# Rotary queries of a latent attention: the swapped halves made by transfers instead of by a second product

## What was changed

The product with the swapped weights is left out. ScalarE copies the one product from the accumulator to memory (`scf(2 + pp)`), four transfers of 32 rows each swap the rows of 32 within each head into another buffer, and VectorE turns from the two buffers, in four steps (`lturn`: two multiplications, then two additions, per pair of heads) that are placed among later projection steps. Both `lr` come right after the first `lq`, and the table transfers (`tables`) move behind the first gate tile. The scores of B wait for the last addition.

```diff
-    lr = [[(0.86, 0.0, [("lr", l, n, pp)])] for pp in range(2)]
+    lr = [[(0.43, 0.6, [("lr", l, n, pp)])] for pp in range(2)]
+    lturn = [[free(("lturn", l, n, pp, i)) for i in range(2)] for pp in range(2)]
...
         two = va[0] + krt[0] + va[1] + krt[1] + norm + va[2] + va[3]
-        two += k[0] + ltr + k[1] + lq[0] + lq[1] + k[2] + lq[2] + lq[3] + k[3] + lr[0] + q[0] + q[1] + lr[1] + tables + q[2] + q[3]
-        two += g[0] + g[1] + g[2] + g[3]
+        two += k[0] + ltr + k[1] + lq[0] + lr[0] + lr[1] + k[2] + lq[1] + lq[2] + k[3] + lturn[0][0] + lq[3] + q[0]
+        two += lturn[0][1] + q[1] + lturn[1][0] + q[2] + lturn[1][1] + q[3] + g[0] + tables + g[1] + g[2] + g[3]
...
TensorE:
                 elif kind == "lr":
+                    bank = BANK[s]
+                    open_bank(bank)
                     pe.wait_ge(*C.at("wqr", l))
-                    for k2 in range(2):
-                        bank = BANK[s + (k2,)]
-                        open_bank(bank)
-                        a = k2 * 256 + pp * 128
-                        for kc in range(2):
-                            m = pe.matmul(PS[bank], wqr[:, kc, a:a + 128], CQN[kc], kc == 0, kc == 1)
-                        m.then_inc(*C.up("plat", *s, k2))
+                    for kc in range(2):
+                        m = pe.matmul(PS[bank], wqr[:, kc, pp * 128:(pp + 1) * 128], CQN[kc], kc == 0, kc == 1)
+                    m.then_inc(*C.up("plat", *s))
ScalarE:
+                elif kind == "lr":
+                    _, l, n, pp = s
+                    ac.wait_ge(*C.at("dproj", l, n, "ckt"))
+                    ac.wait_ge(*C.at("plat", *s))
+                    ac.act(scf(2 + pp), PS[BANK[s]], AF.Copy).then_inc(*C.up("aproj", l, n, "straight", pp))
SyncE:
+                elif kind == "lr":
+                    _, l, n, pp = s
+                    sp.wait_ge(*C.at("aproj", l, n, "straight", pp))
+                    for k in range(4):
+                        to, of = k * 32, (k ^ 1) * 32
+                        sp.dma(scf(4 + 3 * pp)[to:to + 32, :], scf(2 + pp)[of:of + 32, :]).then_inc(*C.landed(f"swap{pp}", l, n, k))
VectorE:
-                    for k2 in range(2):
-                        dv.wait_ge(*C.at("plat", *s, k2))
-                        dv.tt(scf(5 + k2), PS[BANK[s + (k2,)]], CS[:, k2, :], ALU.mult).then_inc(*C.up("dproj", l, n, "turn", pp, k2))
+                elif kind == "lturn":
+                    _, l, n, pp, part = s
+                    if part == 0:
+                        dv.wait_ge(*(C.at("dproj", l, n, "krt", 64) if pp == 0 else C.at("dproj", l, n, "qr", 0, 1)))
+                        dv.wait_ge(*C.at("aproj", l, n, "straight", pp))
+                        dv.tt(scf(5), scf(2 + pp), CS[:, 0, :], ALU.mult).then_inc(*C.up("dproj", l, n, "turn", pp, 0))
+                        dv.wait_ge(*C.at(f"swap{pp}", l, n, 3))
+                        dv.tt(scf(6), scf(4 + 3 * pp), CS[:, 1, :], ALU.mult).then_inc(*C.up("dproj", l, n, "turn", pp, 1))
+                        continue
                     dv.wait_ge(*C.at("dproj", l, n, "turn", pp, 1))
```

More of the change, by code:

```diff
@@ L266, in spend @@
             elif kind == "lr":
[L267 to L270, removed]
+                self.pe = max(self.pe, self.ring[self.turn % len(self.ring)]) + 0.43
+                self.take_ring(self.on_act(self.pe, 0.6))
+            elif kind == "lturn":
+                self.on_dve(0.0, 1.3)
             elif kind in ("krt", "xout"):
@@ L411, in project_steps @@
     if start:
-        two = va[0] + va[1] + norm + va[2] + va[3] + k[0] + ltr + k[1] + lq[0] + lq[1] + k[2] + lq[2] + lq[3] + z(T_KR) + krt[0] + krt[1]
-        two += k[3] + lr[0] + q[0] + q[1] + lr[1] + q[2] + q[3] + g[0] + g[1] + g[2] + g[3]
+        two = va[0] + va[1] + norm + va[2] + va[3] + k[0] + ltr + k[1] + lq[0] + lr[0] + lr[1] + k[2] + lq[1] + lq[2] + z(T_KR) + krt[0] + krt[1]
+        two += lq[3] + k[3] + lturn[0][0] + q[0] + lturn[0][1] + q[1] + lturn[1][0] + q[2] + lturn[1][1] + q[3] + g[0] + g[1] + g[2] + g[3]
     else:
         two = va[0] + krt[0] + va[1] + krt[1] + norm + va[2] + va[3]
-        two += k[0] + ltr + k[1] + lq[0] + lq[1] + k[2] + lq[2] + lq[3] + k[3] + lr[0] + q[0] + q[1] + lr[1] + tables + q[2] + q[3]
-        two += g[0] + g[1] + g[2] + g[3]
+        two += k[0] + ltr + k[1] + lq[0] + lr[0] + lr[1] + k[2] + lq[1] + lq[2] + k[3] + lturn[0][0] + lq[3] + q[0]
+        two += lturn[0][1] + q[1] + lturn[1][0] + q[2] + lturn[1][1] + q[3] + g[0] + tables + g[1] + g[2] + g[3]
     steps, cut = one + two, len(one)
@@ L421, in project_steps @@
         if start:
-            squares, sums, row, out = (end - 35, end - 26), (end - 30, end - 21), end - 18, (end - 13, end - 9)
+            squares, sums, row, out = (end - 37, end - 26), (end - 30, end - 21), end - 18, (end - 13, end - 9)
         else:
@@ L570, in banks @@
             take(s, 0, ROUND_BANKS)
-        elif kind in ("scores", "atail", "btail", "bmix", "lq", "ltr", "xsum"):
+        elif kind in ("scores", "atail", "btail", "bmix", "lq", "lr", "ltr", "xsum"):
             take(s, 3, SCORE_BANKS)
-        elif kind == "lr":
-            take(s + (0,), 3, SCORE_BANKS)
-            take(s + (1,), 3, SCORE_BANKS)
         elif kind in ("xrow", "lrow"):
@@ L636, in build_program @@
         wabs = SB("wabs", [128, 2, 512], BF16)
-        wqr = SB("wqr", [128, 2, 512], BF16)
+        wqr = SB("wqr", [128, 2, 256], BF16)
         wuv = SB("wuv", [128, 512], BF16)
@@ L843, in latent_scores @@
                 t, b = n % NSL, n % 2
+                pe.wait_ge(*C.at("dproj", l, n, "qr", 1, 1))
                 c0 = max(0, j - 4 * t) * 128
@@ L981, in tensor_program @@
                     _, l, n, pp = s
+                    bank = BANK[s]
+                    open_bank(bank)
                     pe.wait_ge(*C.at("wqr", l))
-                    for k2 in range(2):
-                        bank = BANK[s + (k2,)]
-                        open_bank(bank)
-                        a = k2 * 256 + pp * 128
-                        for kc in range(2):
-                            m = pe.matmul(PS[bank], wqr[:, kc, a:a + 128], CQN[kc], kc == 0, kc == 1)
-                        m.then_inc(*C.up("plat", *s, k2))
-                        free[bank] = [("dproj", l, n, "turn", pp, k2)]
+                    for kc in range(2):
+                        m = pe.matmul(PS[bank], wqr[:, kc, pp * 128:(pp + 1) * 128], CQN[kc], kc == 0, kc == 1)
+                    m.then_inc(*C.up("plat", *s))
+                    free[bank] = [("aproj", l, n, "straight", pp)]
                 elif kind == "scores":
@@ L1179, in scalar_program @@
                         i = tile - T_CQ
+                        if (l, n) != (0, 0):
+                            ac.wait_ge(*C.at("dproj", *slab_before(l, n), "turn", 1, 1))
                         ac.wait_ge(*C.at("pz", l, n, tile))
@@ L1442, in vector_program @@
                     dv.copy(QB[:, a:a + 512], PS[BANK[s]]).then_inc(*C.up("dproj", l, n, "qb", hh))
-                elif kind == "lr":
-                    _, l, n, pp = s
-                    dv.wait_ge(*(C.at("dproj", l, n, "krt", 64) if pp == 0 else C.at("dproj", l, n, "qr", 0, 1)))
-                    for k2 in range(2):
-                        dv.wait_ge(*C.at("plat", *s, k2))
-                        dv.tt(scf(5 + k2), PS[BANK[s + (k2,)]], CS[:, k2, :], ALU.mult).then_inc(*C.up("dproj", l, n, "turn", pp, k2))
+                elif kind == "lturn":
+                    _, l, n, pp, part = s
[6 more added lines that the diff above has]
+                        continue
                     dv.wait_ge(*C.at("dproj", l, n, "turn", pp, 1))
@@ L1582, in latent_weights @@
                 po.dma(uk, w_uk_d[l].rearrange("p h d -> p (h d)")).then_inc(*C.landed("uk", l))
-                po.dma(wqr[:, :, :], w_qr_d[l]).then_inc(*C.landed("wqr", l))
+                po.dma(wqr[:, :, :], w_qr_d[l, :, :, 0:256]).then_inc(*C.landed("wqr", l))
             rows_used = [None, None]
```

## What the kernel has to compute

```python
q = (rmsnorm(c_q, g_q) @ w_uq).reshape(B, S, B_HEADS, B_NOPE + B_ROPE)   # 4 heads, 128 + 64, rank 256
q_nope, q_rope = q[..., :B_NOPE], q[..., B_NOPE:]
q_rope = apply_rope(q_rope, cos, sin)
# apply_rope: halves x1, x2 of 32: [x1 * cos - x2 * sin, x2 * cos + x1 * sin]
s = einsum(qn, k_nope) + einsum(qr, k_rope)                              # then scale, mask, softmax, values
```

## The kernel as it stood

| | |
|---|---|
| median of 3 runs | 2049.71 us |
| profiled execution, its own time | 2049.84 us |
| its span (slowest of 8 cores) | 2048.3 us |
| TensorE busy | 1931.5 us, 94% |
| VectorE busy | 1257.0 us, 61% |
| ScalarE busy | 1225.5 us, 60% |
| chain that ended last | PE 77%, DVE 9%, ACT 6%, DMA 5% |

### Its profile

The page is one execution under the profiler, slowest core; times in us unless marked ns, Lnnn a source line. Parts: engine busy times, 40 slices in busy tenths (PEclk is TensorE's granted clock), DMA queues, the critical chain, the costliest instruction groups (busy, mean ns, idle before and its releaser), DMA issues.

```text
span 2048.3 us, 36935 instructions; the slowest of 8 cores (2033.6 to 2048.3 us)
## 1 busy us (share of the span) xinstructions
PE 1931.5 (94%) x14532; PEld 1043.2 (51%) x14532; DVE 1257.0 (61%) x2725; ACT 1225.5 (60%) x2333; POOL 168.2 (8%) x416
## 2 busy tenths in 40 slices
PE   4889999998999999999989999999899999999996
PEld 2345565654556554444434455555455555545453
DVE  4666656467665635666557756564766655277878
ACT  2557585854758576655634475666545657576564
POOL 5000000000000000001120000000000000000000
PEclk9999999999999999999999999999999999999998
DMA  9532212122221373597632211111111208345523
GB/s 180 137 92 70 68 49 78 32 78 63 73 62 33 77 207 130 137 214 200 174 118 71 70 35 58 55 53 37 63 60 55 50 14 212 104 147 182 154 84 118
DMA packets 84790, 199.43 MB, mean 97 GB/s; under 512 B 9750, under 2 KB 26890, under 8 KB 82058
## 3 DMA queue, kind: packets, MB, share of 16 engines
q1 hardware_dynamic: 75050, 167.19, 26.0%
q0 software_dynamic: 9568, 29.89, 8.7%
HBM read 172.27 MB, written 52.03 MB: 110 GB/s over the span
## 4 chain that ended last, share of the span: by engine, by line
PE 77%; DVE 9%; ACT 6%; DMA 5%; issue 2%; POOL 1%; POOLq 0%; DVEq 0%; SPq 0%
PE psa L101 75%; ACT sb_pt L108 3%; DMA sb_ona<-x 2%; ACT sb_sc L108 1%; DVE sb_pt L112 1%; DMA rows<-sb_rwo 1%; PE psa L104 1%; DVE sb_sg L120 1%; DVE sb_sc L112 1%; DVE sb_hb L120 1%; DMA sb_rb<-rows 1%; DMA sb_ckt<-rows 1%; DVE sb_mx L120 1%; ACT sb_sq L108 1%; DVE sb_qa L123 1%
## 5 line engine op out<-in xcount | busy, mean ns | idle before, releaser
L108 ACT ACTIVATE sb_pt<-psa 128x512 bf16<-128x512 f32 (+3 forms) x1248 | 606.4, 556 | 80.5 <-PE psa L101 72.8
L101 PE MATMUL psa<-sb_hb,sb_w 128*128 128x512 bf16 x2560 | 613.4, 382 | 21.1 <-DVE sb_sg L120 10.5
L101 PEld LDWEIGHTS psa<-sb_hb,sb_w 128*128 128x128 bf16 x2560 | 241.0, 98 | 296.4 <-DVE sb_sg L120 18.9
L101 PE MATMUL psa<-sb_qb,sb_ckt 128*128 128x512 bf16 (+3 forms) x1280 | 334.7, 348 | 11.7 <-ACT sb_pt L108 4.6
L112 DVE TENSOR_TENSOR sb_pt<-sb_pt,sb_eb 128x256 bf16<-128x256 bf16 (+2 forms) x608 | 176.0, 296 | 158.1 <-ACT sb_pt L108 147.0
L101 PE MATMUL psa<-sb_ckvt,sb_pt 128*128 128x129 bf16 x2176 | 224.2, 220 | 6.3 <-POOL sb_pt L129 5.3
L101 PEld LDWEIGHTS psa<-sb_ckvt,sb_pt 128*128 128x128 bf16 x2176 | 168.5, 98 | 99.9 <-POOL sb_pt L129 8.9
L101 PE MATMUL psa<-sb_qa,sb_ka 128*128 128x256 bf16 (+3 forms) x896 | 211.6, 300 | 8.2 <-ACT sb_pt L108 4.3
L101 PE MATMUL psa<-sb_w,sb_hb 128*128 128x512 bf16 x896 | 208.4, 379 | 2.2 <-DVE sb_w L112 1.1
L101 PEld LDWEIGHTS psa<-sb_va,sb_pt 128*128 128x128 bf16 x2240 | 134.3, 98 | 98.4 <-DVE sb_pt L112 28.4
L101 PE MATMUL psa<-sb_va,sb_pt 128*128 128x65 bf16 x2240 | 166.6, 194 | 10.5 <-DVE sb_ona L112 7.1
(11 more groups left out here) (162 smaller groups left out, 2605.5 us busy)
## 6 DMA issues: line engine op xcount, KB each, us to landing
sb_xs<-x SPq DMA_DIRECT2D x72, 256.0 KB, 3.8
mixd<-sb_mx SPq DMA_DIRECT2D x128, 128.0 KB, 1.9
sb_xs<-h SPq DMA_DIRECT2D x56, 256.0 KB, 3.7
sb_w<-w_in POOLq DMA_DIRECT2D x24, 512.0 KB, 17.4
sb_rb<-rows SPq DMA_DIRECT2D x38, 256.0 KB, 4.0
sb_w<-h SPq DMA_DIRECT2D x16, 512.0 KB, 11.1
y<-sb_w SPq DMA_DIRECT2D x16, 512.0 KB, 3.2
sb_cs<-ropes SPq DMA_DIRECT2D x30, 256.0 KB
```

The source lines that it names most:

```text
L101: return self.place(lambda h: h.matmul(out, lhsT=lhsT, rhs=rhs, start=start, stop=stop, skip_group_check=skip))
L108: return self.place(lambda h: h.activation(out=out, in_=in_, func=func, scale=scale))
```

## Measured

Change in run time: +0.74%.

The change makes the kernel slower: the ratio of the times is 1.0074, with a 95% interval of 1.006 to 1.0089. The changed kernel took 2065.3 to 2066.8 us, the kernel before 2049.4 to 2051.5 us. (In some executions the cores of one die were granted a lower clock; they are left out of all comparisons, and of the last two experiments only the cores 4 to 7 are read.)

What follows compares the result with a forecast made beforehand. The prediction took TensorE to bound the kernel in the slabs' projection: 16.5 us freed, less some 5 us, leaves about 12 us, so 2049.7 - 12 = 2038 us, 8 times in 10 between 2030 and 2052 us.

Steps and rivals of the forecast that it cites:

- TensorE bounds the projection: In the projection of the 16 slabs: TensorE busy 842.8 of 875 and 622.8 of 640 us, little idle time to recover.
- Leaving out half of the rotary products frees 16.5 us: On TensorE, in each slab's projection: 2 x 0.52 us freed per slab, 16.5 us over 16 slabs, about 12 us arriving.
- a discount of 5 us: Some 5 us off the 16.5, for VectorE being tighter around the rotation and the layers' two first slabs running without attention.
- All that is added lies elsewhere, off the path: Added work does not lengthen the path: ScalarE's 32 copies, 19 us at most 64% busy, VectorE's multiplications and 128 transfers.
- VectorE gets no more work: In the rotation, VectorE keeps its 64 multiplications, of much the same length.
- the transfers: 128 swaps of 64 KB between product and turn: 128 KB lands in 1.9 us, with over 4 us available.
- the multiplications from memory: VectorE's multiplications reading memory instead of an accumulator should last much the same, 0.69 us.
- The strongest way to the other side: Late swaps make VectorE wait about 1.5 us at each of 32 turns: 48 us against 16 saved, about 2080 us.

Runs made afterwards that it cites:

- the last two experiments: Changed kernel with its rotary product run twice at its new place, mean span 2071.2 us; changed kernel without its 128 transfers, 2058.8 us; both on cores 4 to 7.

## Looking back

### Why the prediction was wrong

**The main cause.** The freed time of TensorE was not what the stretch was short of, and the new order of the work made both engines wait. Among a slab's projection steps are k tiles and q tiles (eight products each, for the keys and the queries of A), whose accumulators VectorE empties with k copies and q copies; the turn is VectorE's rotation of the rotary queries. Between a slab's first k copy and its fourth gate product, here called the stretch, TensorE worked 24.1 of 24.5 us before the change (its instructions with 512 columns, 0.216 us each, counted in the trace), and over the q tiles VectorE was as full, 8.30 of 8.7 us. So of the 0.86 us per slab of products that the change takes from TensorE little arrives: with only those 64 instructions taken out, the kernel before took 0.9995 of its time; its stretch became 0.22 us shorter, and TensorE's waits in it grew from 0.3 to 1.0 us.

The new order costs more than that. VectorE's input casts for the next slab, with the other steps that prepare it, slid out of the k tiles' idle time to just ahead of the turn; that slide alone, in the kernel before, lengthened the stretch by 1.00 us per slab and cost 0.67%. The remaining products moved among the k tiles, where VectorE waits for TensorE; running them twice there lengthened the stretch by their full 0.86 us, from 26.02 to 26.88 us. In the changed kernel TensorE has 0.9 us less to do in each stretch and waits 2.6 us instead of 0.3. VectorE's work in it stays at 21.5 to 21.6 us, its idle time before the second to fourth k copy grew from 0.89 to 3.63 us, and the stretch from 24.52 to 26.02 us. Over all 16 stretches that is 19.9 us (403.7 to 423.6 us, means over the cores of one execution each); the time of the slowest core grew by 15.9 us, from 2049.7 to 2065.7 us (medians of three runs), and the rest of an execution varies by some us.

The shares of the loss, as an estimate from single measurements: the products cost 0.86 us at the new place and the one left out was worth 0.22 us at the old, which makes 0.64 us if the one that stayed was worth nothing there, and no run measured that. With the casts put back the changed kernel's stretch is 0.69 us longer than before, which fits; putting them back took off the other 0.81 us.

The Trainium skill (Perfetto Trace Analysis, Optimization Strategy) says that a kernel can have several regimes, with another engine most contended in each. The trace of the changed kernel agrees, within 21 us: over the k tiles TensorE's instructions fill 11.75 of 12.1 us and VectorE's 8.32; over the q tiles VectorE's fill 8.74 of 9.0 us, and TensorE started only 33 instructions, 7.1 us of work.

Point by point; the second and the third are the steps that failed:

- *TensorE bounds the projection, since it is busy 96 to 97% of the time.* In the slab's stretch this was so before the change, but the busy time of the matrix instructions is weak evidence for it, since it covers gaps of up to 0.17 us: 64 products are gone, 13.8 us of work, and the busy time fell by 1.1 us on the slowest cores and by 7 to 8 us on two others. The Trainium skill (Perfetto Trace Analysis, Identifying the Most-Contended Engine) warns that matmul busy share is not a good measure of the headroom and names the weight loads' share beside the rate of arithmetic instead. In this trace that share needs its own full mark: a load of 98 ns goes with an instruction of 0.216 us, so 45% is full. The loads filled 6.89 of 16 us, 43%, around the rotation before the change, which is nearly full, and 2.80 of 9.0 us, 31%, over the q tiles after it.
- *Leaving out half of the rotary products frees 16.5 us, and about 12 of them arrive.* Failed. The 16.5 us were read from rows that hold the end of the last instruction; by the starts it is 13.8 us. Of these 1 us arrived in the slowest core's time, and 0.22 of 0.86 us in the stretch, with the products alone taken out. That VectorE was busy 15.51 of 16 us around the rotation was seen, and then charged as a discount of 5 us instead of as the bound that comes next. The wait of TensorE that was seen there, 0.45 us, was that of a weight load, which runs ahead; the 48 instructions it belongs to took 10.88 us, 10.5 without any wait.
- *All that is added lies elsewhere, off the path.* Failed, and this turned the gain into a loss: the new order was put at nothing, and it costs the 0.86 us of the products among the k tiles and the 0.8 to 1.0 us of the slid steps, per slab. That VectorE gets no more work was right, but where its work stands in the order counts, and the slide, which follows from counting from the end of a list that grew by four, was not looked for in the diff. The step was right for the transfers: without them the stretch took 26.02 us, as with them. It was right for the multiplications from memory, 685 ns as before.
- *The strongest way to the other side: swaps land late and VectorE waits for them.* It did not occur; VectorE's waits after the change name no swap. The time came out on the other side by the order of the work.
- The spreading of the turn, which the prediction did not price, is what kept the loss small: with the two steps of a pair together the ratio is 1.0165.

What stays open: 0.81 and 1.00 us for nearly the same slide in two kernels show that the shares are not independent. The 32 copies of ScalarE, the new places of the latent products (`lq`) and of the table transfers, and the replanned interleave with the attention were not tried by themselves.

### What to carry to other kernels

Before pricing work that is taken from an engine, find how full the next engine is in the very stretch: TensorE waited there for only 0.3 us per slab, but VectorE had 0.4 of 8.7 us free over the q tiles, and most of the work removed turned into waits for it. When steps are placed by counting from the end of a list, adding steps moves the others; list what each engine does between two copies, before and after. Work of a second engine belongs where that engine idles, not where it is wanted last.

### What was unexpected in the hardware

Within one execution the cores differ by some 12 us: in one execution of the kernel before, cores 0 to 7 took 2031.1, 2045.1, 2031.0, 2042.9, 2029.8, 2043.8, 2042.5 and 2030.5 us, at 0.991, 0.989, 0.992, 0.991, 0.991, 0.990, 0.990 and 0.992 in clock. In each pair of neighbours one core is slow here, the one with the lower granted clock, and in other executions it can be the other one: over twelve executions on that chip 44 of 48 pairs were more than 5 us apart, in 40 of them with the slower core at the lower clock. The difference does not lie in the projection: the stretch takes 24.52 us on every core of the traced execution. It lies outside the interleaved parts: the time up to the first k copy is 53.2 to 59.6 us on the eight cores, from the last stretch of the first layer to the first of the second 366.9 to 377.2 us, and behind the last stretch 350.0 to 356.0 us, while the interleaved parts agree within 3.1 us. The time is that of the slowest core, so these differences stand in it beside what the change does per slab. The cause was not tried.
